# Hybrid decoder step: decay input, z gate, D*x, gate projection and output-weight staging rearranged in one loop

## What was changed

Four parts touch the loop. The decay input Rhi (a triangle times each head's da) becomes one product of 2,048 columns in place of sixteen of 128; the second factor is a bf16 copy of da in which each value stands twice. ScalarE applies Silu to z and writes bf16 `zs`, which also gives up the bank; VectorE's z gate goes, and the norm's epsilon is no longer multiplied by 4. D*x is added by sixteen matmuls with diagonal matrices, built once by GpSimd, in place of a GpSimd product and two matmuls with the identity; x times dt goes to its own tile, and the factor exp(...)*dt for the state is formed once for all chunks. ScalarE copies the gate projection into `u`, where VectorE multiplies it in place. At the end of the stage the last short-convolution rows are collected in `scl`, transposed and stored once; the output weights have four buffers, and their loads no longer come behind the eight `sc_p` stores. The final state's transposes and copy come in round 16. `raws_s` is loaded in the next stage.

```diff
-        self.tD = put("tD", [128, 1024], BF16)
+        self.xdt = put("xdt", [128, 1024], BF16)
         self.xdd = put("xdd", [128, 1024], BF16)
+        self.Mb = ring("Mb", 2, [128, 2048], BF16)
         self.dec_all = put("dec_all", [128, 3, NCH * 16], F32)
+        self.dtd = put("dtd", [128, NCH * 16], F32)
+        self.da_p = put("da_p", [128, NCH, 16, 2], BF16)
+        self.diagD = put("diagD", [128, 16, 128], BF16)
         self.CBm = put("CBm", [128, 256], BF16)
-        self.Mb = ring("Mb", 2, [128, 2048], BF16)
         self.t1 = put("t1", [128, 1024], F32)
-        self.th = put("th", [128, 1024], F32)
+        self.zs = put("zs", [128, 1024], BF16)
         self.yn = put("yn", [128, 1024], BF16)
         self.ss2 = put("ss2", [128, 2], F32)
         self.rs2 = put("rs2", [128, 2], F32)
         self.wrb = ring("wrb", NWM, [128, 8, 128], BF16)
-        self.gcb = put("gcb", [128, 512], F32)
+        self.scl = put("scl", [128, 2, 8], F32)
+        self.sclT = put("sclT", [16, 128], F32)
         self.u = ring("u", 2, [128, 2 + 512], F32)
         self.acc = ring("acc", 2, [128, 512], F32)
...
-        self.wo_f = ring("wo_f", 2, [128, 1024], F32)
-        assert top["at"] == at_stage1 + 4096
+        self.wo_f = ring("wo_f", 4, [128, 1024], F32)
+        assert top["at"] == at_stage0 + 16384
...
-    for m in range(8):
-        e.wait_ge(s.v_h, 4 * m + 4)
-        e.dma_start(out=d.sc_p[:, m * 128:(m + 1) * 128].rearrange("r p -> p r"), in_=b.u[1][:, 512:514],
-                    allow_slow_non_contiguous=True).then_inc(s.d_scp, 16)
-
     e.wait_ge(s.p_seg, 2 * NCH)
     e.wait_ge(s.p_y1, NCH)
     e.wait_ge(s.p_st, 2 * NCH)
     for k in range(8):
-        if k >= 2:
-            e.wait_ge(s.a_wo, k - 1)
-        e.dma_start(out=b.wo_f[k % 2][:], in_=d.w_out_t[:, k, :]).then_inc(s.d_wof[k % 2], 16)
+        if k >= 4:
+            e.wait_ge(s.a_wo, k - 3)
+        e.dma_start(out=b.wo_f[k % 4][:], in_=d.w_out_t[:, k, :]).then_inc(s.d_wof[k % 4], 16)
     e.wait_ge(s.a_fin, 1)
     e.dma_start(out=d.ssm_p.rearrange("(j q) n -> q j n", q=128),
                 in_=b.t1[:].rearrange("p (j n) -> p j n", j=8)).then_inc(s.d_fin, 16)
+    e.wait_ge(s.a_scl, 1)
+    e.dma_start(out=d.sc_p.rearrange("r (m p) -> (r m) p", m=8), in_=b.sclT[:]).then_inc(s.d_scp, 16)
     e.wait_ge(s.d_fin, 16)
-    e.wait_ge(s.d_scp, 16 * 8)
+    e.wait_ge(s.d_scp, 16)
...
+    e.dma_start(out=b.raws_s[:], in_=d.st_sc_f).then_inc(s.d_raws, 16)
...
-    def skip_path(c):
-        if c >= 1:
-            e.wait_ge(s.p_y1, c)
-        e.tensor_tensor(out=heads(b.tD[:]), in0=heads(b.x_tok[:, c, :]), in1=b.c_d[:].unsqueeze(2).to_broadcast([128, 16, 64]),
-                        op=ALU.mult).then_inc(s.l_td, 1)
...
     def decay_x(c):
-        e.wait_ge(s.v_xd, c + 1)
-        if c >= 1:
+        if c == 0:
+            e.wait_ge(s.v_dtd, 1)
+        else:
             e.wait_ge(s.p_st, 2 * c)
-        e.tensor_tensor(out=heads(b.xdd[:]), in0=heads(b.x_tok[:, c, :]), in1=per_head(c, 0), op=ALU.mult).then_inc(s.l_xdd, 1)
+        e.tensor_tensor(out=heads(b.xdd[:]), in0=heads(b.x_tok[:, c, :]),
+                        in1=b.dtd[:, c * 16:(c + 1) * 16].unsqueeze(2).to_broadcast([128, 16, 64]),
+                        op=ALU.mult).then_inc(s.l_xdd, 1)
...
+    e.wait_ge(s.v_const, 3)
+    e.tensor_tensor(out=b.diagD[:], in0=b.ident_b[:].unsqueeze(1).to_broadcast([128, 16, 128]),
+                    in1=b.c_d[:].unsqueeze(2).to_broadcast([128, 16, 128]), op=ALU.mult).then_inc(s.l_dd, 1)
...
     given_up = {"cb": (s.v_cbm, 1), "gc": (s.a_gc, 1), "h": (s.v_h, 1), "smp": (s.a_smp, 1), "gb": (s.v_gb, 1),
-                "yT": (s.a_yT, 1), "z": (s.v_zg, 1), "zs": (s.a_us, 1), "y2": (s.v_y2, 1), "st": (s.v_hT, 1)}
+                "yT": (s.a_yT, 1), "z": (s.a_zs, 1), "zs": (s.a_us, 1), "y2": (s.v_y2, 1), "st": (s.v_hT, 1)}
...
     def inside_chunk(c):
-        e.wait_ge(s.l_td, c + 1)
-        if c >= 1:
+        if c == 0:
+            e.wait_ge(s.l_dd, 1)
+        else:
             e.wait_ge(s.v_y1, c)
-        for hf in range(2):
-            e.matmul(ps.Y1[:, hf * 512:(hf + 1) * 512], lhsT=b.ident_b[:], rhs=b.tD[:, hf * 512:(hf + 1) * 512],
-                     start=True, stop=False, skip_group_check=True)
+        for h in range(16):
+            e.matmul(ps.Y1[:, h * 64:(h + 1) * 64], lhsT=b.diagD[:, h, :], rhs=b.x_tok[:, c, h * 64:(h + 1) * 64],
+                     start=(h % 8 == 0), stop=False, skip_group_check=True)
         e.wait_ge(s.v_mb, c + 1)
         e.wait_ge(s.v_xd, c + 1)
         for h in range(16):
             last = e.matmul(ps.Y1[:, h * 64:(h + 1) * 64], lhsT=b.Mb[c % 2][:, h * 128:(h + 1) * 128],
-                            rhs=b.x_tok[:, c, h * 64:(h + 1) * 64], start=False, stop=(h % 8 == 7), skip_group_check=True)
+                            rhs=b.xdt[:, h * 64:(h + 1) * 64], start=False, stop=(h % 8 == 7), skip_group_check=True)
         last.then_inc(s.p_y1, 1)
...
+        if r == NCH:
+            e.wait_ge(s.v_hT, 2 * NCH)
+            e.wait_ge(s.a_exp, 2 * NCH)
+            for j in range(8):
+                last = e.transpose(ps.SG[:, j * 128:(j + 1) * 128], b.hT[:, j * 128:(j + 1) * 128], b.ident_f[:])
+            last.then_inc(s.p_fin, 1)
     gate_b(31)
-    e.wait_ge(s.v_hT, 2 * NCH)
-    e.wait_ge(s.a_exp, 2 * NCH)
-    for j in range(8):
-        last = e.transpose(ps.SG[:, j * 128:(j + 1) * 128], b.hT[:, j * 128:(j + 1) * 128], b.ident_f[:])
-    last.then_inc(s.p_fin, 1)
+    e.wait_ge(s.v_scl, 8)
+    e.wait_ge(s.a_fin, 1)
+    e.transpose(ps.SG[0:16, 0:128], b.scl[:].rearrange("p r m -> p (r m)"), b.ident_f[:]).then_inc(s.p_scl, 1)
...
     def gate_c(k):
         e.wait_ge(s.p_gc, k + 1)
-        if k >= 1:
-            e.wait_ge(s.v_h, k)
-        act(b.gcb[:], mixer_bank(ps, ("gc", k))[:], AF.Copy, s.a_gc)
+        if k >= 2:
+            e.wait_ge(s.v_tap, 2 * (k - 1))
+            e.wait_ge(s.v_edge, k)
+        if k >= 5 and k % 4 == 1:
+            e.wait_ge(s.v_scl, k // 4)
+        act(b.u[k % 2][:, 2:514], mixer_bank(ps, ("gc", k))[:], AF.Copy, s.a_gc)
...
-            act(b.th[:, hf * 512:(hf + 1) * 512], mixer_bank(ps, ("z", 2 * c + hf))[:], AF.Tanh, s.a_th, scale=0.5)
+            act(b.zs[:, hf * 512:(hf + 1) * 512], mixer_bank(ps, ("z", 2 * c + hf))[:], AF.Silu, s.a_zs)
...
-        e.wait_ge(s.d_wof[k % 2], 16 * (k // 2 + 1))
-        act(b.wo_a[:, k, :], b.wo_f[k % 2][:], AF.Identity, s.a_wo, scale=b.c_nssd[:, k:k + 1])
+        e.wait_ge(s.d_wof[k % 4], 16 * (k // 4 + 1))
+        act(b.wo_a[:, k, :], b.wo_f[k % 4][:], AF.Identity, s.a_wo, scale=b.c_nssd[:, k:k + 1])
...
+        if r == NCH:
+            e.wait_ge(s.p_fin, 1)
+            e.wait_ge(s.a_yn, 2 * NCH)
+            act(b.t1[:], ps.SG[:], AF.Copy, s.a_fin)
     for k in range(8):
         out_weights(k)
-    e.wait_ge(s.p_fin, 1)
-    e.wait_ge(s.a_yn, 2 * NCH)
-    act(b.t1[:], ps.SG[:], AF.Copy, s.a_fin)
+    e.wait_ge(s.p_scl, 1)
+    act(b.sclT[:], ps.SG[0:16, 0:128], AF.Copy, s.a_scl)
...
     def decay_input(c):
         if c >= 1:
             e.wait_ge(s.p_seg, 2 * c)
-        for h in range(16):
-            last = e.tensor_scalar(out=b.Rhi[:, h * 128:(h + 1) * 128], in0=b.tri_b[:], scalar1=b.da_tok[:, c, h:h + 1],
-                                   scalar2=None, op0=ALU.mult)
-        last.then_inc(s.v_rhi, 1)
+        mul(b.Rhi[:].rearrange("p (h l t) -> p h l t", h=16, t=2),
+            b.tri_b[:].rearrange("p (l t) -> p l t", t=2).unsqueeze(1).to_broadcast([128, 16, 64, 2]),
+            b.da_p[:, c, :, :].unsqueeze(2).to_broadcast([128, 16, 64, 2]), s.v_rhi)
...
     def x_times_dt(c):
-        e.wait_ge(s.l_td, c + 1)
-        xc = b.x_tok[:, c, :].rearrange("p (h q) -> p h q", h=16)
-        mul(xc, xc, bc3(b.dt_tok[:, c, :], 16, 64), s.v_xd)
+        if c >= 1:
+            e.wait_ge(s.p_y1, c)
+        mul(b.xdt[:].rearrange("p (h q) -> p h q", h=16), b.x_tok[:, c, :].rearrange("p (h q) -> p h q", h=16),
+            bc3(b.dt_tok[:, c, :], 16, 64), s.v_xd)
...
-    def z_gate(c):
-
-        for hf in range(2):
-            th = b.th[:, hf * 512:(hf + 1) * 512]
-            e.wait_ge(s.a_th, 2 * c + hf + 1)
-            e.scalar_tensor_tensor(out=th, in0=th, scalar=1.0, in1=mixer_bank(ps, ("z", 2 * c + hf))[:], op0=ALU.add,
-                                   op1=ALU.mult).then_inc(s.v_zg, 1)
...
-        e.wait_ge(s.v_zg, 2 * c + 2)
+        e.wait_ge(s.a_zs, 2 * c + 2)
         e.wait_ge(s.v_y1, c + 1)
-        mul(b.t1[:], b.t1[:], b.th[:], s.v_gated)
+        mul(b.t1[:], b.t1[:], b.zs[:], s.v_gated)
...
         u = b.u[k % 2]
         if k >= 2:
             e.wait_ge(s.v_tap, 2 * (k - 1))
-        if k >= 5 and k % 4 == 1:
-            e.wait_ge(s.d_scp, 16 * (k // 4))
...
             e.tensor_copy(u[:, 0:2], b.u[(k - 1) % 2][:, 512:514]).then_inc(s.v_edge, 1)
         e.wait_ge(s.p_h, k + 1)
         e.wait_ge(s.a_gc, k + 1)
```

(52 more changed lines are left out.)

## The computation

```python
def hybrid_mixer(u, ...):
    z, xbc, dt_raw, g_b, g_c, h = jnp.split(u @ w_in, SPLITS, axis=-1)
    xbc = silu(causal_dwconv(xbc, ...))
    xs, bs, cs = jnp.split(xbc, ...)              # 16 heads of 64, 2 groups, state 128
    dt = softplus(dt_raw + ssd_dt_bias);  a = -exp(ssd_a_log)
    # per chunk of 128 tokens: da = dt*a, xd = xs*dt
    a_cum = cumsum(da);  decay = exp(where(mask, a_cum[l] - a_cum[s], -inf))
    y_diag = einsum(C B^T, decay, xd)
    states = einsum(B, exp(a_cum[-1] - a_cum), xd)
    h_next = exp(a_cum[-1]) * h_prev + states
    y_off = einsum(C, h_prev, exp(a_cum))
    y = (y_diag + y_off + ssd_d[:, None] * xs) * silu(z)
    y_ssd = group_rms_norm(y, 2 groups, EPS) * ssd_norm_w
    y_sc = g_b * causal_dwconv(g_c * h, st_sc_conv, sc_conv_w)     # 3 taps
    return concat([y_ssd, y_sc]) @ w_out
# then x + m, a ConvFFN, x + f, and a final norm
```

## The kernel as it stood

| of the profiled execution | before |
|---|---|
| its own time, us | 1462.49 |
| span of the slowest core (core 5), us | 1461.4 |
| span of the other cores, us | 1447.5 to 1461.0 |
| mean granted TensorE clock, core 5 | 0.900 |
| busy, whole span: PE / DVE / ACT / POOL, us | 1089.0 / 755.0 / 491.9 / 257.8 |
| busy, 264 to 677 us: PE / DVE / ACT / POOL, us | 320.19 / 300.08 / 162.20 / 122.38 |
| granted clock, 264 to 677 us | 0.88 |
| busy, 677 to 722.5 us: PE / DVE / ACT, us | 3.83 / 2.80 / 10.88 |
| DVE, Rhi: 256 instructions, us in all | 46.3 |
| POOL, tD (x times D): 16 instructions, us in all | 30.4 |

### One profiled run, no edit

The page is one execution under the profiler, slowest core; times in us unless marked ns, Lnnn a source line. Parts: engine busy times, 40 slices in busy tenths (PEclk is TensorE's granted clock), DMA queues, the critical chain, the costliest instruction groups (busy, mean ns, idle before and its releaser), DMA issues.

```text
span 1461.4 us, 17980 instructions; the slowest of 8 cores (1447.5 to 1461.4 us)
## 1 busy us (share of the span) xinstructions
PE 1089.0 (75%) x5937; PEld 512.4 (35%) x5937; DVE 755.0 (52%) x988; ACT 491.9 (34%) x727; POOL 257.8 (18%) x308
## 2 busy tenths in 40 slices
PE   1457772767778777886279978999999996099995
PEld 1223331323333333343034433444444443034442
DVE  3506666677777677763059952435434435012222
ACT  2234554334343434352312233344344343001101
POOL 2201000223333324230035620000000000000000
PEclk9979996888888989898589998999999999589998
DMA  6334100240141101408579923212222220922232
GB/s 173 106 49 74 23 1 4 36 15 9 22 4 19 22 1 23 15 9 68 147 238 300 304 97 64 36 30 37 34 33 36 34 33 5 173 72 101 102 114 78
DMA packets 37898, 100.08 MB, mean 68 GB/s; under 512 B 7712, under 2 KB 9728, under 8 KB 36880
## 3 DMA queue, kind: packets, MB, share of 16 engines
q0 software_dynamic: 13392, 30.97, 16.4%
q1 hardware_dynamic: 24416, 67.95, 15.6%
HBM read 103.39 MB, written 26.92 MB: 89 GB/s over the span
## 4 chain that ended last, share of the span: by engine, by line
PE 44%; DVE 18%; DMA 14%; issue 10%; ACT 8%; POOL 2%; another core or an unknown queue 2%; SPq 2%; ACTq 0%; DVEq 0%; POOLq 0%
DVE p2acca L1496 3%; DVE p2accb L1496 3%; PE p5ua L808 3%; PE p5ub L808 3%; PE p5uc L808 3%; PE p5gb L808 3%; PE p5gd L808 3%; PE p5ga L808 3%; PE p5ud L808 3%; DMA wd<-w_down_t 3%; PE p5gc L808 2%; DVE Rhi L1574 2%; DMA wo_fb<-w_out_t 2%; PE Rb L808 2%; PE Rc L808 2%
## 5 line engine op out<-in xcount | busy, mean ns | idle before, releaser
L1496 DVE SCALAR_TENSOR_TENSOR p5acca<-p5rawa,c_cwf,p5acca 128x2048 f32<-128x2048 f32 x22 | 51.7, 2351 | 113.5 <-ACT p5acca L1176 112.4
L1496 DVE SCALAR_TENSOR_TENSOR p5accb<-p5rawb,c_cwf,p5accb 128x2048 f32<-128x2048 f32 x22 | 51.7, 2352 | 83.1 <-ACT p5accb L1176 82.0
L1169 PE MATMUL p6ba<-wd,hff 128*128 128x512 bf16 (+1 forms) x198 | 46.8, 395 | 46.9 <-DMA wd<-w_down_t 46.9
L1496 DVE SCALAR_TENSOR_TENSOR p2acca<-p2rawa,c_cwx,p2acca 128x2048 f32<-128x2048 f32 x18 | 42.3, 2352 | 42.0 <-ACT p2acca L1176 40.8
L688 POOL TENSOR_TENSOR tD<-x_tok,c_d 128x1024 bf16<-128x1024 bf16 x16 | 30.4, 1902 | 165.6 <-PE Y L979 148.9
L1574 DVE TENSOR_SCALAR Rhi<-tri_b,da_tok 128x128 bf16<-128x128 bf16 x256 | 46.3, 262 | 12.9 <-ACT dec_all L1176 12.9
L1176 ACT ACTIVATE p6ja<-p6ya 128x1024 bf16<-128x1024 f32 (+1 forms) x9 | 9.5, 1056 | 127.0 <-DVE p6ya L1493 127.0
L1496 DVE SCALAR_TENSOR_TENSOR p2accb<-p2rawb,c_cwx,p2accb 128x2048 f32<-128x2048 f32 x18 | 42.3, 2351 | 18.5 <-ACT p2accb L1176 17.3
L1169 PEld LDWEIGHTS p6ba<-wd,hff 128*128 128x128 bf16 (+1 forms) x198 | 19.7, 100 | 72.5 <-issue 51.1
L941 PE MATMUL SG<-Rhi,lst_b 128*128 128x512 bf16 x64 | 21.5, 422 | 30.7 <-ACT Mbb L1176 12.5
L1169 PE MATMUL p6bb<-wd,hff 128*128 128x512 bf16 (+1 forms) x198 | 44.2, 379 | 0.0
(11 more groups left out here) (614 smaller groups left out, 2663.6 us busy)
## 6 DMA issues: line engine op xcount, KB each, us to landing
wd<-w_down_t POOLq DMA_DIRECT2D x5, 1024.0 KB, 24.6
ssm_s<-oba SPq DMA_DIRECT2D x8, 512.0 KB, 5.4
ssm_s<-obb SPq DMA_DIRECT2D x8, 512.0 KB, 5.7
y_p<-p6oa SPq DMA_DIRECT2D x8, 512.0 KB, 2.9
y_p<-p6ob SPq DMA_DIRECT2D x8, 512.0 KB, 2.9
p1xa<-xp SPq DMA_DIRECT2D x6, 512.0 KB, 4.1
p4xa<-xp SPq DMA_DIRECT2D x6, 512.0 KB, 5.2
x_d<-p4ya SPq DMA_DIRECT2D x6, 512.0 KB, 3.7
```

Of the source, the lines that this page charges most:

```text
L1169: last = e.matmul(bank[0:n, :], lhsT=b.hff[:, k, c0:c0 + n], rhs=b.wd[:, k, hf * 512:(hf + 1) * 512], start=(k == 0), stop=(k == NFT - 1))
L1496: e.scalar_tensor_tensor(out=out, in0=in0, scalar=scalar, in1=in1, op0=ALU.mult, op1=op1).then_inc(sem, 1)
```

## A guess before measuring

TensorE, busy 320 of 413 us in the woven stage, was taken to set the pace, with waits each round. Rounds minus 20 and the stage's end minus 23 took 1456.6 us to about 1414, range 1392 to 1440.

## Timing with the edit

New time over old: 0.944, so faster.

The changed kernel takes 1379.2 us, against 1460.9 us for the kernel before on the same chips: a ratio of 0.944, 95% interval 0.942 to 0.947. (Ratios and medians here leave out the executions in which one die ran at a lower clock.)

The account below looks back on a forecast made before the run.

Parts of the forecast that it names:

- the term for the z banks: Woven stage's rounds: ScalarE giving up the banks saves waits of about 35 us and slow products of 10, minus 45.
- That shortens nothing by itself: In the rounds, VectorE losing th (1.36 us a round) and sixteen small products a chunk was said to save nothing alone.
- The table loads, plus 20: Loads before Exp lengthen the segment product's wait for ScalarE by about 1.3 us in each of 16 rounds, plus 20.
- The load before Silu: In each round, the table load of 1.28 us ahead of Silu was said to hide under the z products.
- Plus 5 for the sixteen D*x matmuls: In the rounds, sixteen D*x matmuls on TensorE in place of two were said to add 5 us.
- The stage's end: Four output-weight loads start near 659 us, the last lands near 690 instead of 716: minus 23.
- The slower side: Every table load before Exp drops TensorE's clock: 95 us for 32 loads in place of 20, about 1489 us; chance 0.05.

## Looking back

### Why the prediction was wrong on the size

The direction and both places were right; the time was 82 us less where 43 were forecast, split into 50 for the loop (20 forecast) and 30 for the stage's end (23 forecast).

**The main cause.** Before, VectorE held the two PSUM banks of the z projection until it had done taps, the decay input Rhi and the z gate, in that order; TensorE stood before the bank, and then ran at a lower clock. Two parts of the change shorten that one path: ScalarE's Silu gives the banks up directly, and Rhi takes 1.22 us instead of 2.69. With both undone the loop ended at 671.3 us (mean of eight cores), against 674.9 before and 624.7 changed: they are 47 of the loop's 50 us. They do not add up. With Rhi alone undone the kernel took 1377 us, no different from the changed 1379; with the z gate alone back on VectorE, 1388; with both, 1422. Each opens the same path, and the second finds it open.

**The step that failed is the term for the z banks: minus 45.** It was added up from waits of about 35 us and slow products of 10. With Tanh in place of Silu, which has neither the bank wait nor table loads, the loop ended at 602.0, 69 us sooner than with both parts undone. So the release and Rhi are worth some 69 us before the loads, not 45, and both halves of the term were too small. With both undone TensorE waited 42.5 to 43.4 us for these banks; in the kernel before it was 39.7 us on the slowest core and 44.2 to 53.6 on the others. The slow products are the larger miss. TensorE's busy time in the loop, for almost the same products, was 324 us with both undone (granted clock 0.88), 306 as changed (0.92) and 297 with Tanh (0.95), on one core of each: 27 us against the 10 that I gave it. Waits of 42.5 us and 27 us of slow running make up the 69. One such place: 3.64 us of wait, and then 3.57 us in place of 1.89 for eight matmuls.

**"That shortens nothing by itself", of VectorE's shorter work, failed too.** It holds once the banks are ScalarE's: Rhi in sixteen products then costs nothing measurable. But while VectorE held them, the 1.47 us a chunk cost 34 us in 16 rounds, more than their own 24, as Rhi stood ahead of the gate. It should have been read as a part of the bank's path, from the order of VectorE's program. The forecast for the loop was 45 less, 20 more for table loads and 5 more for D*x, in sum 20 less; the runs show 69 less for the banks, 23 more for the loads, and 4 less for all the rest, in sum 50 less.

**The table loads, plus 20, held.** With Tanh in place of Silu, and so without them, the loop ended 23 us sooner and the kernel took 1354 us. They show where they were expected, in the waits for Exp: 33.2 us against 21.7. The load before Silu was said to hide; it did so only in part, as the waits of 11.1 us for Silu's result show, of which the Tanh run has none. The Trainium skill's page "ScalarE: Activation LUTs", section "Table sets: the hidden batching unit", lists tanh in the set of exp, and gives 1283 ns for a load under "What ACT_TABLE_LOAD costs"; the trace agrees with both, with 34 loads of 1283 ns where Silu stands between Exps and 6 where Tanh did. That section of the Trainium skill's page "ScalarE: Activation LUTs", "What ACT_TABLE_LOAD costs", adds a drain of about 1380 ns to every switch. The measurement decides here: a load added 1.40 us in all between two instructions that stand back to back without it.

**Plus 5 for the sixteen D*x matmuls did not come.** On core 5 TensorE was busy 15.6 us with the 32 products by the identity before, and 11.4 with the 256 narrow ones that take their place (14.3 with the z gate and Rhi undone). With the z gate and Rhi undone, but these kept, the loop ended 4 us sooner than before; the first wait for Rhi was 2.4 us shorter there (4.2 against 6.7, on one core), which is a part of it.

**The stage's end: nearly the right size for the wrong reason.** The forecast put 23 us down to the earlier start of the output weights, with four buffers; the end came 30 us shorter. With the start put back alone the time did not move (1379 us): the wait at the end grew from 11.2 to 16.3 us, and the loop ended 6 us sooner, as the last tile of the input weights no longer landed beside the output weights (waits of 0.5 us at most instead of 2.8 to 5.8). What the forecast missed is the store ahead of the weights in the queue. It writes 256 single values, and the 512 KB behind it landed after 21.8 us, where 3.5 to 7 are usual without it. I had that row and took the time as the load's own. Other traffic did not take its place: between 682 and 694 us the DMA engines of that core moved 1 to 9 GB/s in all, against 116 to 390 on one core while the weights loaded in the run with the late start. With the eight scattered stores put back, four buffers and all, TensorE waited 26.9 us at the end, 16 us more than changed: 5 for the late start, which the store brings with it, and 11 for the store's own delay. The rest of the 30, from 40.8 to 26.9 us, came with the other changes there, the depth of four and the final state copied out earlier, and perhaps with a last store that held up less (the first tile landed after 12 to 23 us before, after 13 to 20 here). These were not tried apart. The Trainium skill's page "DMA: Bandwidth & Descriptors", section "Rules for kernel authors", says that a non-contiguous last dimension becomes one descriptor per element and should be rearranged; the traces agree with its advice: one contiguous store of the collected rows landed after 1.4 us.

**The slower side did not come.** It asked that the load before every Exp or Silu stop TensorE long enough to drop the clock; 28 more loads lengthened the loop by 23 us, 0.8 us each.

**Left open.** Before, TensorE had waits in the loop for which the profile names no releaser: two on the slowest core, of 7.0 and 7.7 us, one each of 6.5 to 7.1 on three others, none on four. One of them:

```profile
316.72 3.57 PE L808 MATMUL Rc<-xnT,wrbc 128*128 128x512 bf16 x8 [7.66 <-remote]
```

All five end 16.9 to 18.0 us after a scattered store was issued (this one at 298.70). In the changed kernel, and in every run without these stores, no engine has such a wait in this stage; with the stores put back, two cores have them again, on other engines. So they go with the stores, and may be 4 us of the loop's gain in the mean (15 on the slowest core). How a store holds up engines that do not wait for it is not shown.

### What to carry to other kernels

Price a wait for a buffer by everything that the releasing engine does ahead of the release, and by the clock of what follows. When two edits shorten the same path, predict them together and undo them singly and jointly: each alone may look worthless. And before reading a slow load as shared bandwidth, look at what was issued just ahead of it: behind a store of 256 single values half a megabyte landed after 12 to 23 us here, while on the one core looked at the DMA engines moved 1 to 9 GB/s for most of the time.

### What the runs showed of the hardware

A product whose second factor is broadcast in pairs keeps the rate of a plain bf16 product: Rhi took 1217 to 1225 ns for 2,048 columns, as did the masked product Mb (1224 in the median), and the sixteen of 128 took 2.69 us. VectorE and GpSimd side by side took longer. Free of waits on each other, GpSimd's xdd and VectorE's xdt now overlap in many rounds, and take 2412 and 2071 ns in the mean; in a round in which they do not overlap (441.26 and 434.76 us) they take 1.90 and 1.22 us. On the other hand y times the z gate, which overlapped GpSimd's D*x and took 1624 ns in the median before, takes 1225 now:

```profile
L1500 DVE TENSOR_TENSOR t<-t,zs x16: 1225/1225/1226, 285.4 to 599.3; 128x1024 f32<-128x1024 f32 x16
```

A table load adds little beyond its own length: from the start of hTb to the start of Mb it is 2.35 us with the load (396.45 to 398.80) and 0.95 without (401.56 to 402.51, before), 1.40 us more, of which the load is 1.28.
